# Attention in a two-stream trunk layer: three PSUM places shared by the scores, a pair's output and the last query tile

## What was changed

Scores, the outputs of the pairs and the last query tile (`qt4`) now share places 0, 1 and 3 by a plan made at build time; each is told who held its place before. The transposes keep place 2. TensorE issues the scores of unit i+3 ahead of the transposes of unit i. The first scores are issued before the transposes of the fourth query tile, and the last query tile is transposed after unit 0. VectorE copies a unit's transposed blocks before it takes the maximum of the unit three further on, and takes a pair's output before both. The three groups of four filler matmuls beside the last three units go; the group of two before the last output stays.

```diff
                        ("sp4", 4), ("nsp4", 4), ("lm", 4), ("lr", 4), ("ls", 4), ("lp", 4), ("lq", 4), ("hb", 8),
-                       ("fin", 4), ("gcol", 1), ("nmx", 2), ("rsum", 4 * TT), ("rinv", 4 * TT), ("info", 6 * TT),
+                       ("fin", 4), ("gcol", 1), ("nmx", 3), ("rsum", 4 * TT), ("rinv", 4 * TT), ("info", 6 * TT),
                        ("pause", 4), ("eps", 1)])
...
 SLOT = [EARLY[i] if i < len(EARLY) else (i + 1) % 4 for i in range(len(FRONT))]
+SLOT[JOB["qt4"]] = 0
...
     return sum(d for i, (_, d) in enumerate(FRONT[:n + 1]) if SLOT[i] == SLOT[n])
-LAST_IN_SLOT = [drained_count(max(i for i in range(len(FRONT)) if SLOT[i] == s)) for s in range(4)]
...
 VALUES_AT = 6
+T_SLOT = 2
+def score_plan():
+    slot, before, out = [3, 1, 3, 1, 0], ["qt2", "qt3", 0, 1, "qt4"], []
+    recent = [(3, 2), (1, 3), (0, 4)]
+    while len(slot) < len(UNITS):
+        j = len(slot)
+        if j > PER_PAIR + 3 and (j - 3) % PER_PAIR == VALUES_AT:
+            s, (place, _) = len(out), recent.pop(0)
+            out.append(place)
+            recent.append((place, f"output{s}"))
+        place, held = recent.pop(0)
+        slot.append(place)
+        before.append(held)
+        recent.append((place, j))
+    return slot, before, out + [3]
+S_SLOT, S_AFTER, O_SLOT = score_plan()
+def scores_at(i):
+    return {0: (2,), 1: (3,), 2: (4, 5)}.get(i, (i + 3,) if i + 3 < len(UNITS) else ())
...
             if t < LT:
-                return copy(probT[p % 2][:, h % 2, t, :], psum[:, 2, 0:NT])
-            return copy(probT_ctx[p % 2][:, h % 2, :], psum[:, 2, 0:NCTX])
+                return copy(probT[p % 2][:, h % 2, t, :], psum[:, T_SLOT, 0:NT])
+            return copy(probT_ctx[p % 2][:, h % 2, :], psum[:, T_SLOT, 0:NCTX])
...
                     ins.then_inc(filled, 1)
-            queries(0)
-            heads_T("kt5", KT - 1)
-            for t in range(1, TT):
-                queries(t)
-                heads_T(f"qt{t - 1}", KT + t - 1)
-            o = begin("wc")
-            pe.wait_ge(s_wb, 1)
-            mm(o[:, 0:2 * LOGITS], ones[0:LOGITS, :], shift_diag.rearrange("p i n -> p (i n)"), start=True, stop=True) \
-                .then_inc(filled, 1)
             def scores(i):
                 h, t = UNITS[i]
-                if i >= 2:
-                    pe.wait_ge(s_prob, i - 1)
+                held = S_AFTER[i]
+                if i == 0:
+                    wait_drained(pe, "kt5", "qt0")
+                if held == f"output{(i - PER_PAIR) // PER_PAIR - 1}":
+                    pe.wait_ge(s_oTd, (i - PER_PAIR) // PER_PAIR)
+                elif held in JOB:
+                    wait_drained(pe, held)
                 else:
-                    pe.wait_ge(drained[i], LAST_IN_SLOT[i])
+                    pe.wait_ge(s_prob, held + 1)
                 if t == LT:
                     wait_drained(pe, "qt4")
-                q, o = qT[0:QK, h, t * P:(t + 1) * P], psum[:, i % 2, :]
+                q, o = qT[0:QK, h, t * P:(t + 1) * P], psum[:, S_SLOT[i], :]
                 if t < LT:
...
+            queries(0)
+            heads_T("kt5", KT - 1)
+            for t in range(1, TT):
+                queries(t)
+                if t == TT - 1:
+                    scores(0)
+                heads_T(f"qt{t - 1}", KT + t - 1)
+            o = begin("wc")
+            pe.wait_ge(s_wb, 1)
+            mm(o[:, 0:2 * LOGITS], ones[0:LOGITS, :], shift_diag.rearrange("p i n -> p (i n)"), start=True, stop=True) \
+                .then_inc(filled, 1)
             def probabilities_T(i):
...
                 if i == 0:
-                    pe.wait_ge(drained[2], LAST_IN_SLOT[2])
+                    wait_drained(pe, "wc")
                 pe.wait_ge(s_prob, i + 1)
...
                 for j in range(n):
-                    ins = flip(psum[:, 2, j * P:(j + 1) * P], prob[i % 3][:, j * P:(j + 1) * P], ident)
+                    ins = flip(psum[:, T_SLOT, j * P:(j + 1) * P], prob[i % 3][:, j * P:(j + 1) * P], ident)
                 ins.then_inc(s_T, 1)
...
                     pe.wait_ge(s_pT, PER_PAIR * (p + 1))
-                    if p:
+                    pe.wait_ge(s_prob, min(PER_PAIR * (p + 1) + VALUES_AT + 1, len(UNITS)))
+                    if p and O_SLOT[p] == O_SLOT[p - 1]:
                         pe.wait_ge(s_oTd, p)
...
                         at = (2 * p + i) * VD
-                        mm(psum[i * VD:(i + 1) * VD, 3, 0:NLAT], v_sb[:, kt, at:at + VD],
+                        mm(psum[i * VD:(i + 1) * VD, O_SLOT[p], 0:NLAT], v_sb[:, kt, at:at + VD],
                            probT[p % 2][:, i, :, j * P:(j + 1) * P], start=(j == 0), stop=(j == LT))
...
                     at = (2 * p + i) * VD
-                    ins = mm(psum[i * VD:(i + 1) * VD, 3, NLAT:NT], v_sb[:, LT, at:at + VD], probT_ctx[p % 2][:, i, :],
+                    ins = mm(psum[i * VD:(i + 1) * VD, O_SLOT[p], NLAT:NT], v_sb[:, LT, at:at + VD], probT_ctx[p % 2][:, i, :],
                              start=True, stop=True)
...
                         w = rinv[:, p % 2, t, i:i + 1].broadcast_to([P, VD])
-                        ins = mm(psum[i * VD:(i + 1) * VD, 2, t * P:(t + 1) * P], w, ident, start=True, stop=True)
+                        ins = mm(psum[i * VD:(i + 1) * VD, T_SLOT, t * P:(t + 1) * P], w, ident, start=True, stop=True)
                 ins.then_inc(s_bc, 1)
...
-            for i in range(2):
-                scores(i)
-            heads_T("qt4", KT + TT - 1)
+            scores(1)
             for i in range(len(UNITS)):
-                if i + 2 < len(UNITS):
-                    scores(i + 2)
                 if i > PER_PAIR and i % PER_PAIR == VALUES_AT:
...
                     values(i // PER_PAIR - 1, 3, TT)
-                if i >= len(UNITS) - 3:
-                    pe.wait_ge(s_prob, i)
-                    spin(4, (i - 1) % 2)
+                for j in scores_at(i):
+                    scores(j)
                 probabilities_T(i)
-            spin(2, 0)
+                if i == 0:
+                    heads_T("qt4", KT + TT - 1)
+            spin(2, 3)
             values(H // 2 - 1, 0, TT)
...
                 queries_act(t)
+                if t == TT - 1:
+                    queries_T(t - 1)
                 head_root(KT + t)
...
                     keys_T(KT - 1)
-                else:
+                elif t < TT - 1:
                     queries_T(t - 1)
...
                     act.wait_ge(s_ri, p - 1)
-                A(prob[i % 3][:, 0:w], psum[:, i % 2, 0:w], ACT.Exp, bias=tiny("nmx", i % 2, 1),
+                A(prob[i % 3][:, 0:w], psum[:, S_SLOT[i], 0:w], ACT.Exp, bias=tiny("nmx", i % 3, 1),
                   accum_out=rsum[:, p % 2, t, h % 2:h % 2 + 1]).then_inc(s_prob, 1)
...
                     act.wait_ge(s_oTd, p)
-                A(inv_all, psum[:, 2, 0:NT], ACT.Copy).then_inc(s_bcd, 1)
+                A(inv_all, psum[:, T_SLOT, 0:NT], ACT.Copy).then_inc(s_bcd, 1)
...
                     take_T(act, i, lambda o, x: A(o, x, ACT.Copy)).then_inc(s_pT, 1)
-                if i + 2 < len(UNITS):
-                    exps(i + 2)
+                for j in scores_at(i):
+                    exps(j)
                 if i > PER_PAIR and i % PER_PAIR == VALUES_AT - 1:
...
-            def queries_dve(t):
+            def queries_sums(t):
                 n = KT + t
...
                     .then_inc(s_krs, 1)
+            def queries_normed(t):
+                n = KT + t
+                b = n % 2
                 dve.wait_ge(s_hr, n + 1)
...
                     take_rows()
-            for t in range(TT):
-                queries_dve(t)
-            take_shift()
...
                 dve.wait_ge(s_S, i + 1)
-                v.tensor_reduce(tiny("nmx", i % 2, 1), psum[:, i % 2, 0:w], AX.X, ALU.max,
+                v.tensor_reduce(tiny("nmx", i % 3, 1), psum[:, S_SLOT[i], 0:w], AX.X, ALU.max,
                                 negate=True).then_inc(s_nmx, 1)
...
                 dve.wait_ge(s_bcd, p + 1)
-                v.tensor_tensor(oT[:, p, :], psum[:, 3, 0:NT], inv_all, ALU.mult).then_inc(s_oTd, 1)
-            for i in range(2):
-                maxima(i)
-            take_queries(TT - 1)
+                v.tensor_tensor(oT[:, p, :], psum[:, O_SLOT[p], 0:NT], inv_all, ALU.mult).then_inc(s_oTd, 1)
+            for t in range(TT):
+                queries_sums(t)
+                if t == TT - 1:
+                    take_shift()
+                    for i in range(2):
+                        maxima(i)
+                queries_normed(t)
             for i in range(len(UNITS)):
                 p = i // PER_PAIR
-                if i + 2 < len(UNITS):
-                    maxima(i + 2)
+                if p and i % PER_PAIR == VALUES_AT:
+                    take_output(p - 1)
+                if i == 2:
+                    maxima(4)
                 if i % 2 == 0:
...
                     take_T(dve, i, v.tensor_copy).then_inc(s_pT, 1)
```

(6 more changed lines are left out.)

## The computation

```python
def attend(q, k, v):
    s = jnp.einsum('bqhe,bkhe->bhqk', q, k).astype(F32) * ATTN_SCALE
    pr = jax.nn.softmax(s, axis=-1).astype(v.dtype)
    return jnp.einsum('bhqk,bkhv->bqhv', pr, v)
```

## Baseline

| what | value |
|---|---|
| median of three runs | 1052.89 us |
| the profiled execution's own time | 1048.16 us |
| its span in the trace | 1046.3 us |
| TensorE (PE) busy, of the span | 987.6 us (94%) |
| VectorE (DVE) busy | 515.8 us (49%) |
| ScalarE (ACT) busy | 232.9 us (22%) |
| PE's share of the chain that ended last | 80% |
| DMA's share of that chain | 11% |
| mean granted TensorE clock | 0.984 |
| first scores start / last pair's output starts | 271.10 / 358.73 us |
| row maximum of 128x640 (line 2088, within 268 to 354 us) | 728 ns |
| exponential of 128x640 (line 1592, same stretch) | 726 ns |
| copy of transposed blocks, 128x640, on VectorE (line 546, same stretch) | 817 ns |

### One profiled run, no edit

The page is one execution under the profiler, slowest core; times in us unless marked ns, Lnnn a source line. Parts: engine busy times, 40 slices in busy tenths (PEclk is TensorE's granted clock), DMA queues, the critical chain, the costliest instruction groups (busy, mean ns, idle before and its releaser), DMA issues.

```text
span 1046.3 us, 11771 instructions
## 1 busy us (share of the span) xinstructions
PE 987.6 (94%) x4340; PEld 588.9 (56%) x4340; DVE 515.8 (49%) x1018; ACT 232.9 (22%) x464; POOL 264.7 (25%) x268
## 2 busy tenths in 40 slices
PE   8999999999899999999999999999999998878785
PEld 7666566655555677777777777745574333322231
DVE  3478651246645345567667555537673322222223
ACT  3223430134545311111111111111111222111121
POOL 0333210112630223445365334200010211211201
PEclk9999999999999999999999999999999999998998
DMA  9844355000000371221312411274379999999995
GB/s 369 338 155 180 131 216 207 1 6 2 1 1 1 101 292 51 84 68 51 101 51 70 163 60 61 80 280 163 113 293 366 337 403 399 398 427 399 403 407 175
DMA packets 37770, 193.67 MB, mean 185 GB/s; under 512 B 7674, under 2 KB 12602, under 8 KB 27856
## 3 DMA queue, kind: packets, MB, share of 16 engines
q1 hardware_dynamic: 32944, 182.31, 45.3%
q0 software_dynamic: 4624, 10.06, 3.9%
q10 hardware_dynamic: 144, 0.52, 0.1%
HBM read 185.50 MB, written 14.09 MB: 191 GB/s over the span
## 4 chain that ended last, share of the span: by engine, by line
PE 80%; DMA 11%; DVE 3%; issue 2%; ACT 1%; SPq 1%; POOL 0%; POOLq 0%; DVEq 0%; ACTq 0%
PE psum L1113 23%; PE psum L1331 7%; PE psum L869 7%; PE psum L1147 7%; PE psum L1189 7%; DMA r_bv<-in_w_e 4%; PE psum L1347 4%; PE psum L963 3%; DMA r_w<-in_w_ada 3%; PE psum L1047 3%; DMA r_w<-in_w_e 2%; PE psum L1063 2%; PE psum L1074 2%; PE psum L992 2%; DMA r_w<-h_scratch,tab 2%
## 5 line engine op out<-in xcount | busy, mean ns | idle before, releaser
L1113 PE MATMUL psum<-r_h,r_w 128*128 128x320 f32 x512 | 143.6, 433 | 0.0
L2607 POOL TENSOR_TENSOR r_w<-r_w 128x512 f32<-128x512 f32 x64 | 84.6, 1330 | 221.8 <-PE psum L1113 155.6
L1113 PEld LDWEIGHTS psum<-r_h,r_w 128*128 128x128 f32 x512 | 97.1, 190 | 40.6 <-issue 0.3
L1113 PE MATMUL psum<-r_ys,r_w 128*128 128x320 f32 x384 | 111.2, 432 | 0.0
L1113 PEld LDWEIGHTS psum<-r_ys,r_w 128*128 128x128 f32 x384 | 73.0, 190 | 30.4
L1616 ACT ACTIVATE r_bv<-r_bv 128x320 f32<-128x320 f32 x64 | 30.1, 470 | 239.1 <-DVE r_bv L2144 239.1
L2635 POOL DMA_INDIRECT out_y<-r_bv,tab x17 | 26.8, 1576 | 201.8 <-DVE r_bv L2408 201.8
L1189 PE MATMUL psum<-r_w,r_bv 128*128 128x512 f32 x160 | 72.2, 597 | 0.0
L2153 DVE TENSOR_TENSOR r_t<-psum,r_t 128x320 f32<-128x320 f32 x112 | 52.3, 484 | 9.3 <-PE psum L1147 7.9
L2144 DVE TENSOR_TENSOR sqbuf<-psum,r_bv 128x320 f32<-128x320 f32 x32 | 15.7, 492 | 64.3 <-PE psum L1113 64.3
L2130 DVE SCALAR_TENSOR_TENSOR r_t<-r_bv,r_t 128x320 f32<-128x320 f32 x48 | 46.7, 974 | 1.2 <-ACT r_bv L1616 1.2
(11 more groups left out here) (461 smaller groups left out, 2009.3 us busy)
## 6 DMA issues: line engine op xcount, KB each, us to landing
r_a<-in_w_ada SPq DMA_DIRECT2D x8, 2048.0 KB, 8.7
r_w<-in_w_gate SPq DMA_DIRECT2D x32, 512.0 KB, 4.7
r_a<-in_w_e SPq DMA_DIRECT2D x6, 2048.0 KB, 31.4
r_c<-in_w_e SPq DMA_DIRECT2D x5, 2048.0 KB, 30.5
r_c<-in_w_e SPq DMA_DIRECT2D x8, 1024.0 KB, 34.8
r_w<-in_w_e SPq DMA_DIRECT2D x4, 2048.0 KB, 34.5
r_ys<-in_w_e SPq DMA_DIRECT2D x4, 2048.0 KB, 36.0
r_bv<-in_w_e SPq DMA_DIRECT2D x4, 2048.0 KB, 37.0
```

The costliest lines, as they stand in the source:

```text
L1113: ins = mm(gate_bank(u, n), w[:, k, :], x[:, k, :], start=(k == 0), stop=(k == HK - 1))
L2607: g.tensor_tensor(w_mix[n], x, y, op).then_inc(s_wm, 1)
```

## On the chip

The edit hardly moved the run time (+0.29%).

The changed kernel is slower. It takes 1055.18 us (median of 20 runs, 1052.44 to 1058.83) against 1052.82 us (median of 20 runs, 1048.58 to 1056.89), a ratio of 1.0029 with a 95% interval of 1.0017 to 1.0041, which is 1.8 to 4.3 us.

The account below looks back on a forecast made before the run. The prediction took TensorE to bound the attention and summed 1.7 + 2.5 + 0.8 = 5.0 us, so 1052.9 - 5.0 = 1047.9 us. It predicted 1048.0 us, range 1043.5 to 1052.0 us.

Parts of the forecast that it names:

- TensorE bounds the attention, and only gaps can be won: Attention, 271 to 359 us: nearly all matmuls at full clock; the change removes none that matters, only closes small PE gaps.
- In the middle: Middle of the attention: a third unit of lead and the copy ahead of the maximum close two thirds of gaps, 2.5 us.
- At the start: Start of the attention: first scores issued before the fourth query tile's transposes and an earlier first exponential win about 1.7 us.
- At the end: Attention's end, 4.98 us from unit 36's transposes to last output: fillers go, one transpose place stays; gain 0.8 us.
- The way to the slower side: Three pair outputs holding places cost scores 2 us each, late query tile 1.5 us: about 1055.5 us; slower's chance 0.07.
- The difference reaches the end: Stages behind the attention, bound by PE or by loads awaiting freed buffers, pass on the 5.0 us gain: 1047.9 us.
- the 3.8 us: Middle of the attention: PE short by 1.23, 0.43, 1.12 and 1.06 us in four 10 us stretches, laid to score places.

## Review

### Why the prediction was wrong

The main cause of the measured outcome is the order of VectorE's queue, which the prediction counted as a help. The change puts the copy of an even unit's transposed blocks ahead of the maximum of the unit three further on. With ScalarE's queue this closes a ring, from an even unit's transposes over VectorE's copy and maximum and ScalarE's exponential and copy to the next even unit's transposes. The ring takes 3.99 us where the same two full units took 3.56 us before. With the maximum put first again and nothing else undone, two units take 3.55 us, the stretch from the last query product to the last pair's output falls from 92.10 to 88.63 us (89.78 us before the change), and the kernel runs at 0.9993 (0.9980 to 1.0006) of the kernel before, where the changed one runs at 1.0029. With VectorE's order kept and the exponential moved behind ScalarE's copy, two units take 3.38 to 3.46 us and the kernel runs at 0.9989 (0.9975 to 1.0002).

Point by point:

- *TensorE bounds the attention, and only gaps can be won.* Right for the kernel before, where from 290 us on every stretch of 10 us has PE busy for 8.88 us or more. The change undid it: in the changed kernel the ring sets the pace of the full units, and PE waits for it.
- *In the middle, a third unit of lead and the copy ahead of the maximum close two thirds of 3.8 us, a win of 2.5 us.* This is the step that failed. It took the two edits together as if both shortened a wait. The shared places and the lead, with the rest of the change but for VectorE's order, do: with the maximum first a pair takes 21.50 us for 22.09. The copy first instead adds a path through two queues. The prediction looked at how long a place is held (728 ns and 726 ns) and never at what stands behind what on VectorE and ScalarE. All parts of the change but VectorE's order win 1.15 us. In the changed kernel the middle lost 2.3 us instead.
- *At the start, 1.7 us from issuing the first scores sooner.* Wrong. The waits of 0.74 and 0.85 us became 0.83 and 1.04 us. The first unit's transposes begin 6.89 us after the last query product instead of 7.73, but the last query tile's transposes, which used to fill the time before them, now come after. The scores of unit 3 begin 8.31 us after that point, against 8.27 us. The work was reordered and no gap closed. The first four units still use only two places, so the scores of unit 2 wait 1.04 us for the exponential of unit 0. That exponential starts at 273.33 us, right behind a table load of 1.28 us on ScalarE (272.03 us) that both kernels have, though the scores of unit 0 were issued at 268.56 us. It came only 0.84 us sooner, counted from the last query product.
- *At the end, 0.8 us from the fillers.* Wrong in size. From pair 2's output to pair 3's it is 10.74 us in both kernels. The fillers had filled waits for the one transpose place, and with them gone PE waits 0.96, 0.84 and 0.43 us there. Nothing shows that dropping them cost time: the granted clock of every stretch from 270 to 370 us is 1.00 in both traces, the level of 2.4 GHz, and the two kernels that lack them too and have the ring cut are level with the kernel before. No run put the fillers back alone.
- *The way to the slower side: pair outputs that hold a place cost the scores 2 us each, and the late query tile 1.5 us.* The direction came true by another road. In the changed kernel's attention PE's waits ahead of scores are 0.83, 1.04 and 0.33 us, all before the first pair's output; none is for a place that an output held. The 0.33 us is the wait of unit 4's scores for the query tile's place. With the maximum first the shared places are all still there, and the stretch from output to output falls below that of the kernel before (21.50 for 22.09 us).
- *The difference reaches the end.* Right. 2.32 us in the attention, 1.8 to 4.3 us in the measured times.

The prediction also read the gaps in the middle wrongly. It gave the 3.8 us to the places of the scores. The waits of the kernel before say otherwise (L1063 are transposes, L1047 scores; at `<-issue` the profile names no releaser):

```profile
287.32 0.74 PE L1063 MATMUL psum<-consts,r_t 128*128 128x128 f32 x5 [0.66 <-ACT r_w L1606]
289.06 0.74 PE L1063 MATMUL psum<-consts,sqbuf 128*128 128x128 f32 x5 [0.57 <-DVE r_w L546]
...
292.71 1.13 PE L1047 MATMUL psum<-r_a,r_bv 96*128 96x512 f32 x2 [0.32 <-ACT sqbuf L1592]
...
311.29 0.73 PE L1063 MATMUL psum<-consts,r_d 128*128 128x128 f32 x5 [0.74 <-issue]
...
314.94 1.12 PE L1047 MATMUL psum<-r_a,r_bv 96*128 96x512 f32 x2 [0.32 <-ACT r_d L1592]
```

With the like pair at 333.38 and 337.03 us, 2.71 us are waits of transposes, which a third place for scores does not touch, and 0.96 us are waits of scores for an exponential.

In the changed kernel VectorE stood idle for 1.12 us until it could copy unit 10's blocks at 295.95 us, and took the maximum of unit 13 only behind that, at 296.69 us, although the last matmuls of that unit's scores had started at 294.77 us and take 0.38 us in the trace. The Trainium skill, "PSUM — Partial Sum Buffer", section "Engine vs sequencer instructions", says it in general: "ScalarE/VectorE/GpSimdE queues are strict FIFO." The trace agrees for VectorE.

The same gap of 0.42 us, seven times in the changed kernel, looks like a lack of buffers. The Trainium skill, "Perfetto Trace Analysis", section "Optimization Strategy", says that a gap that repeats on the engine that should be full "can mean there isn't enough SBUF/PSUM for the next tile". Here the two kernels that closed it (one of them all but the first) kept every place as it was and changed only the order in one queue, so the order was the cause of this one.

### What to carry to other kernels

Before an instruction is moved ahead of another on one engine, follow the whole ring: what each engine's next instruction waits for, and what stands behind that instruction in its own queue. The ring's length over the units that it spans must stay below the time that the bounding engine needs for them. Here a ring of 3.99 us, where 3.38 us is the least that a run showed for the same two units, turned a win of 1.15 us in the trace into a loss of 2.32 us. A win from a reordered start is real only if the same point of the work comes sooner, counted from a common point; fixed windows of the trace hide that.

### What the runs showed of the hardware

The spread between executions of one kernel was larger than the effect. The changed kernel took 1052.44 to 1058.83 us in 20 runs. Its mean granted clock was 0.981 in the fastest run and 0.974 in the slowest, though not every run fits (1058.48 us came at 0.979). In the two profiled executions the attention and the stages up to 818 us account for 1.9 us of a difference of 4.3 us in span. The other 2.4 us arose behind that, while the experts' weights stream in. The changed kernel's stretches there:

```profile
850.00:900.00 50.00, 44.67 (x188) 15.44 (x185) 13.29 (x24) 7.88 (x12) 10.44 (x8) 0.93 1.02 405
900.00:950.00 50.00, 41.26 (x174) 14.63 (x173) 11.94 (x22) 8.26 (x13) 7.78 (x6) 0.93 1.02 409
```

The mean granted clock is 0.93 there, between the levels of 1.2 and 2.4 GHz but near the upper; the kernel before had 0.97 in both stretches. The kernel with the maximum first, which runs the same program behind the attention, had this:

```profile
850.00:900.00 50.00, 43.61 (x184) 15.57 (x182) 12.74 (x23) 8.94 (x14) 8.69 (x7) 0.93 1.02 402
900.00:950.00 50.00, 42.42 (x174) 14.86 (x172) 11.90 (x21) 9.19 (x15) 7.78 (x6) 0.90 1.02 410
```

Its clock is no higher, yet its whole span is 1046.6 us, so the clock of these two stretches does not account for the 2.4 us. From the same product of the experts' stage (816.2 us before, 818.1 us after) to the end of the span it is 230.1 us before and 232.5 us after; the two kernels with one queue's order altered take 231.2 and 230.7 us, with the same program there as the changed one. So 1.8 us of spread lies between three single executions of one and the same program. That all of the 2.4 us is such spread is likely but not shown.
